# A hybrid encoder layer on eight cores: a held PSUM bank, work handed from VectorE to GpSimd, and key stores, residual steps and a table load at new places

## The diff under test

The bank of the key rope projection is left out of the ring until the next start of the ring, and for tiles after the first the ring spans all eight banks in the first part of the front. VectorE's key rope comes after its evacuation of the transposes. For tiles 2 to 7 the normalisation of the latents is done by GpSimd (five products; ScalarE has put the gain in), and GpSimd adds the two halves of the query rope, 128 rows at a time, after which VectorE copies them to the head rows. The four residual steps of the first layer norm (L991 writing sb_htm) are spread over the first down half instead of standing as one block. ScalarE runs a one-column Exp after the last silu of the up projection. The key and value stores are issued after the last product instead of at column block 18 (tiles 2 and on).

```diff
@@ -45,7 +45,9 @@
 C_EPS = C_IC + 64
 MASKED = -30000.0
 PAIRED = ((2, 0), (2, 1), (2, 2), (3, 0), (2, 3), (3, 1), (2, 4), (3, 2), (2, 5), (3, 3), (3, 4), (3, 5))
-NCONST = C_EPS + 1
+C_ZERO = C_EPS + 1
+RESIDUAL_AT = (("down", 0, 4, 0), ("down", 0, 5, 1), ("down", 0, 18, 1), ("down", 0, 3, 2))
+NCONST = C_ZERO + 1
 
 
 class Signals:
@@ -83,17 +85,21 @@
     def __init__(self):
         self.i, self.lo, self.hi = 0, 0, 8
         self.emptied = {}
+        self.held = None
 
     def span(self, lo, hi):
         self.lo, self.hi = lo, hi
 
     def start(self, lo, hi, i):
         self.lo, self.hi, self.i = lo, hi, i
+        self.held = None
 
     def take(self, *keys):
         i = self.i
         if i < self.lo or i >= self.hi:
             i = self.lo
+        if i == self.held:
+            i = i + 1 if i + 1 < self.hi else self.lo
         self.i = i + 1 if i + 1 < self.hi else self.lo
         return i, self.swap(i, *keys)
 
@@ -245,6 +251,7 @@
         ident = sb("ident", [128, 128], BF16)
         ones = sb("ones", [128, 128], F32)
         expo = sb("expo", [128, 1], F32)
+        warm = sb("warm", [128, 1], F32)
         poolw = sb("poolw", [128, 512], BF16)
         kmeta = sb("kmeta", [128, 8 * 128], BF16)
         vmeta = sb("vmeta", [128, 1024], BF16)
@@ -281,6 +288,7 @@
         ra, rb = sq[3], sq[4]
         cv = [cc[0][:, 0:528], cc[0][:, 528:1056], cc[1][:, 0:528], cc[2][:, 0:528], cc[1][:, 528:1056], cc[2][:, 528:1056]]
         ptmp = cv[4:6]
+        qsum = [arena[:, (14 + r) * T:(15 + r) * T] for r in range(2)]
         rec = cn[0:64, 0:2 * T].bitcast(F32)
         rec_odd = cn[0:64, 2 * T:4 * T].bitcast(F32)
         hbn = [qa[:, s * D:(s + 1) * D] for s in range(4)]
@@ -426,6 +434,8 @@
             def front1(j0):
                 if j0 == 0:
                     first_transposes()
+                else:
+                    banks.span(0, 8)
                 for j in both(j0):
                     for c2 in range(4):
                         pe.wait_ge(*S.at(("hT", "in", j, c2)))
@@ -437,6 +447,8 @@
                                 key = ("kr", j)
                                 group(key, ("krb", j), 8, lambda kc: w[:, kc * 256 + n * 128:kc * 256 + n * 128 + 64],
                                       lambda kc: xT(j, kc), size(j)[0])
+                                if j0 > 0:
+                                    banks.held = BK[key]
                             else:
                                 key = ("cq", j, ci)
                                 group(key, ("sq", j, ci), 8, lambda kc: w[:, kc * 256 + n * 128:kc * 256 + (n + 1) * 128],
@@ -751,8 +763,12 @@
                         Tt = size(j)[0]
                         p = ps[BK[("cq", j, ci)]]
                         act.wait_ge(*S.at(("cq", j, ci)))
-                        act.activation(out=own(j, mca, ca)[ci][:, 0:Tt], in_=p[:, 0:Tt], func=AF.Copy).then_inc(
-                            *S.up("act_latent", ("cqc", j, ci)))
+                        if j >= 2:
+                            act.activation(out=ca[ci][:, 0:Tt], in_=p[:, 0:Tt], func=AF.Identity, bias=cst(C_ZERO),
+                                           scale=cst(C_QG + ci)).then_inc(*S.up("act_latent", ("cqc", j, ci)))
+                        else:
+                            act.activation(out=own(j, mca, ca)[ci][:, 0:Tt], in_=p[:, 0:Tt], func=AF.Copy).then_inc(
+                                *S.up("act_latent", ("cqc", j, ci)))
                         act.activation(out=own(j, msq, sq)[ci][:, 0:Tt], in_=p[:, 0:Tt], func=AF.Square).then_inc(
                             *S.up("act_latent", ("sq", j, ci)))
                 for g in range(4):
@@ -895,6 +911,10 @@
                             silu(i, jc - 1)
                     elif tok == ("down", 0, 0, 0):
                         silu(i, NFC - 1)
+                        if i + 1 < NT:
+                            act.wait_ge(*S.at(("half", 1)))
+                            act.activation(out=warm[:, :], in_=expo[:, :], func=AF.Exp, scale=1.0).then_inc(
+                                *S.up("act_warm", ("warm", i)))
                     elif tok[0] == "front2":
                         front2(i + 1, tok[1])
                     elif tok[0] == "score" and tok[2] == 0:
@@ -1044,8 +1064,18 @@
                                                      in1=own(j, msq, sq)[q][:, 0:Tt], op0=ALU.mult, op1=ALU.mult).then_inc(
                                 *S.up("dve_latent", ("cn", j, c0 + ci)))
 
+            def place_query_rope(j, r):
+
+                dve.wait_ge(*S.at(("qadd", j, r)))
+                for n in range(4):
+                    h = 4 * r + n
+                    dve.tensor_copy(out=qa[64:96, h * T:(h + 1) * T], in_=qsum[r][32 * n:32 * n + 32, :]).then_inc(
+                        *S.up("dve_rope", ("qs", j, h)))
+
             def front2(j0, part):
                 r = part // 2
+                if j0 >= 2 and part in (2, 4):
+                    place_query_rope(j0, r - 1)
                 for j in both(j0) if part < 4 else ():
                     Tt, w = size(j)[0], step(j)
                     rope, ta, tb = own(j, mrope, ropet), own(j, msq, sq)[3], own(j, msq, sq)[4]
@@ -1053,12 +1083,16 @@
                         dve.wait_ge(*S.at(("qr", j, r)))
                         if r == 1:
                             dve.wait_ge(*S.at(("qs", j, 3)))
+                        elif j >= 2:
+                            dve.wait_ge(*S.at(("ms", j, 1)))
                         dve.tensor_tensor(out=ta[:, 0:Tt], in0=ps[BK[("qr", j, r)]][:, 0:Tt], in1=rope[:, 0:Tt], op=ALU.mult).then_inc(
                             *S.up("dve_rope", ("qra", j, r)))
                     else:
                         dve.wait_ge(*S.at(("qw", j, r)))
                         dve.tensor_tensor(out=tb[:, 0:Tt], in0=ps[BK[("qw", j, r)]][:, 0:Tt], in1=rope[:, w:w + Tt], op=ALU.mult).then_inc(
                             *S.up("dve_rope", ("qrb", j, r)))
+                        if j >= 2:
+                            continue
                         dve.wait_ge(*S.at(("qrb", j, r)))
                         for n in range(4):
                             h = 4 * r + n
@@ -1183,9 +1217,8 @@
                 center(j, "l1", s, hrow(j, s), 2)
                 spread(j, "l1", s, hrow(j, s), 2, hnorm(j, "l1", s), "dve_hb", ("hb", "l1", j, s))
 
-            def residual_l1(j):
-                for s in range(4):
-                    spread(j, "l1", s, htm[s], 2, htm[s], "dve_normed", ("nrm", "l1", j, s))
+            def residual_l1(j, s):
+                spread(j, "l1", s, htm[s], 2, htm[s], "dve_normed", ("nrm", "l1", j, s))
 
             def evacuate_l1(j):
                 Tt = size(j)[0]
@@ -1210,11 +1243,17 @@
                 for tok in ORDER[i]:
                     if tok[0] == "up" and tok[3] == 7:
                         convolve(i, tok[1], tok[2])
-                    elif tok == ("down", 0, 0, 0):
-                        residual_l1(i)
-                        dve.wait_ge(*S.at(("nrm", "l1", i, 3)))
+                    elif i == 0 and tok == ("down", 0, 0, 0):
+                        for s in range(4):
+                            residual_l1(0, s)
+                    elif i > 0 and tok in RESIDUAL_AT:
+                        if tok == RESIDUAL_AT[0]:
+                            dve.wait_ge(*S.at(("cwh", i, NFC - 1)))
+                        residual_l1(i, RESIDUAL_AT.index(tok))
                     elif tok[0] == "down" and tok[2] == NFC - 1:
                         half, s = tok[1], tok[3]
+                        if half == 0:
+                            dve.wait_ge(*S.at(("nrm", "l1", i, s)))
                         dve.wait_ge(*S.at(("down", i, s, half)))
                         h = htm[s][:, half * 512:(half + 1) * 512]
                         dve.scalar_tensor_tensor(out=h, in0=h, scalar=ALPHA, in1=ps[BK[("down", i, s, half)]][:, :],
@@ -1285,13 +1324,13 @@
                     head_end(0, tok[1])
             merge(0)
             for i in range(NT):
-                if i + 1 < NT:
-                    key_rope(i + 1)
                 if i == 0:
                     evacuate_l1(-1)
                 evacuate_l1(i)
                 if i + 1 < NT:
-                    latent_norm(i + 1)
+                    key_rope(i + 1)
+                if i == 0 and NT > 1:
+                    latent_norm(1)
                 period(i)
                 if i + 1 < NT:
                     merge(i + 1)
@@ -1394,6 +1433,21 @@
                         pool.tensor_tensor(out=s[to][:, 0:Tt], in0=s[to][:, 0:Tt], in1=s[add][:, 0:Tt], op=ALU.add).then_inc(
                             *S.up("pool_latent", ("sqadd", j) if key == "sqadd" else ("sqsum", j, key)))
 
+            def latent_norm(j, q):
+
+                pool.wait_ge(*S.at(("rms", j, q)))
+                for ci in ((0, 1, 2), (3, 4))[q]:
+                    pool.wait_ge(*S.at(("cqc", j, ci)))
```

(24 more changed lines are left out.)

## What the kernel has to compute

```python
h = layer_norm(concat(meta, x))
v_pool, c_q, c_kv, k_rope, g_logit = split(h @ w_in)          # 512, 384, 256, 32, 2048
q = rms_norm(c_q) * q_norm_g @ w_uq                           # 8 heads, 64 plain + 32 rope
q_rope, k_rope = rope(q[..., 64:]), rope(k_rope)
ckv = rms_norm(c_kv) * kv_norm_g
k_nope, v = ckv @ w_uk, ckv @ w_uv
y_mla = softmax(mask(q k^T * 96**-0.5)) v @ p_mla             # keys up to the end of the query's chunk of 64
y_pool = multiscale_pool(v_pool) @ p_pool
t = (sigmoid(g0) * y_pool + sigmoid(g1) * y_mla) @ w_out
h = layer_norm(2**0.25 * h + t)
gate, up = split(conv3(h @ w_ffn_up))                         # 2 x 2816
out = layer_norm(2**0.25 * h + (silu(gate) * up) @ w_down)
```

## Where the time went without the edit

| what | value |
|---|---|
| median of three runs | 2412.32 us (2409.16 to 2427.34) |
| the profiled execution, its own time | 2406.33 us |
| its span, slowest core | 2404.5 us (the others from 2384.4) |
| granted TensorE clock, the cores | 0.966 to 0.971 |
| TensorE busy | 2176.8 us, 91% |
| VectorE busy | 1673.9 us, 70% |
| ScalarE busy | 1311.4 us, 55% |
| GpSimd busy | 604.8 us, 25% |
| chain that ended last | PE 63%, DMA 13%, DVE 12%, issue 7%, ACT 2%, POOL 1% |

### One profiled run, no edit

The page is one execution under the profiler, slowest core; times in us unless marked ns, Lnnn a source line. Parts: engine busy times, 40 slices in busy tenths (PEclk is TensorE's granted clock), DMA queues, the critical chain, the costliest instruction groups (busy, mean ns, idle before and its releaser), DMA issues.

```text
span 2404.5 us, 38995 instructions; the slowest of 8 cores (2384.4 to 2404.5 us)
## 1 busy us (share of the span) xinstructions
PE 2176.8 (91%) x10716; PEld 1000.3 (42%) x10926; DVE 1673.9 (70%) x2140; ACT 1311.4 (55%) x2012; POOL 604.8 (25%) x910
## 2 busy tenths in 40 slices
PE   4588978979899999999999999999999999999796
PEld 2244433434344444444444444444444444444342
DVE  7656766667787878678757886478853788235685
ACT  3533636236553567347772578625788256895160
POOL 3113651124313241123202340022400134000141
PEclk9799998989899999999999999999999999999898
DMA  9786896759566345744666345563464645345442
GB/s 220 162 197 161 166 223 170 255 112 224 166 190 227 130 154 166 230 150 152 160 170 235 125 167 171 158 226 126 158 179 115 231 137 167 86 124 163 157 149 97
DMA packets 133403, 406.28 MB, mean 169 GB/s; under 512 B 15708, under 2 KB 23004, under 8 KB 133164
## 3 DMA queue, kind: packets, MB, share of 16 engines
q1 hardware_dynamic: 98288, 283.69, 37.6%
q0 software_dynamic: 31424, 113.06, 19.1%
q10 hardware_dynamic: 3488, 7.04, 1.0%
HBM read 366.30 MB, written 75.76 MB: 184 GB/s over the span
## 4 chain that ended last, share of the span: by engine, by line
PE 63%; DMA 13%; DVE 12%; issue 7%; ACT 2%; POOL 1%; DVEq 0%; another core or an unknown queue 0%; SPq 0%; ACTq 0%; POOLq 0%
PE ps L656 17%; PE ps L391 11%; PE ps L557 10%; PE ps L578 10%; PE ps L676 10%; DMA sb_wslot<-wtb 6%; DMA sb_wslot<-wts 3%; PE ps L629 3%; DVE sb_qa L1065 2%; DVE sb_cc L1203 2%; DVE sb_htm L983 2%; DMA wtb<-sb_wslot 2%; DVE sb_stat L972 1%; DVE sb_stat L973 1%; PE ps L403 1%
## 5 line engine op out<-in xcount | busy, mean ns | idle before, releaser
L656 PE MATMUL ps<-sb_hTh,sb_wslot 128*128 128x512 bf16 x2758 | 633.7, 384 | 21.1 <-DMA sb_wslot<-wts 11.7
L837 ACT ACTIVATE sb_pt<-ps 128x1024 bf16<-128x1024 f32 x576 | 573.9, 1000 | 142.7 <-PE ps L557 127.4
L676 PE MATMUL ps<-sb_wslot,sb_arena 128*128 128x512 bf16 x1357 | 458.0, 387 | 37.3 <-DMA sb_wslot<-wts 19.6
L656 PEld LDWEIGHTS ps<-sb_hTh,sb_wslot 128*128 128x128 bf16 x2816 | 275.6, 99 | 357.1 <-issue 40.1
L391 PE MATMUL ps<-sb_hTx,sb_wslot 128*128 128x512 bf16 (+1 forms) x1628 | 388.3, 383 | 33.6 <-DVE sb_cc L1022 22.2
L1203 DVE SCALAR_TENSOR_TENSOR sb_cc<-ps,sb_consts,sb_cc 128x511 f32<-128x511 f32 x352 | 262.7, 746 | 79.8 <-ACT sb_cc L878 64.7
L878 ACT ACTIVATE sb_cc<-ps,sb_consts 128x512 f32<-128x512 f32 x352 | 272.1, 778 | 77.9 <-PE ps L656 64.8
L557 PE MATMUL ps<-sb_qa,sb_kslot 96*128 96x512 bf16 x896 | 302.0, 385 | 12.2 <-ACT sb_pt L837 10.9
L1129 DVE RECIPROCAL sb_cn<-ps 64x512 f32<-64x512 f32 x56 | 188.1, 3359 | 152.8 <-PE ps L578 152.2
L1418 POOL TENSOR_TENSOR sb_arena<-sb_cc 128x512 bf16<-128x512 f32 x176 | 226.5, 1287 | 260.2 <-ACT sb_cc L886 257.9
L578 PE MATMUL ps<-sb_pt,sb_kslot 128*128 128x512 bf16 x877 | 289.8, 380 | 1.1
(11 more groups left out here) (161 smaller groups left out, 2357.7 us busy)
## 6 DMA issues: line engine op xcount, KB each, us to landing
sb_wslot<-wtb SPq DMA_DIRECT2D x362, 512.0 KB, 4.5
sb_wslot<-wts POOLq DMA_DIRECT2D x70, 512.0 KB, 9.0
wtb<-sb_wslot SPq DMA_DIRECT2D x54, 512.0 KB, 9.1
sb_kslot<-kvv SPq DMA_DIRECT2D x96, 256.0 KB, 4.9
sb_kslot<-kvk SPq DMA_DIRECT2D x96, 192.0 KB, 3.9
out<-sb_htm POOLq DMA_DIRECT2D x32, 512.0 KB, 5.7
res<-sb_xr POOLq DMA_DIRECT2D x28, 512.0 KB, 5.3
sb_htm<-res POOLq DMA_DIRECT2D x28, 512.0 KB, 7.4
```

Source lines behind the costliest of these rows:

```text
L656: ins = pe.matmul(ps[b][:, :], lhsT=wu[:, kc * 256 + br * 128:kc * 256 + (br + 1) * 128], rhs=hTh[:, kc * T:(kc + 1) * T], start=kc == 0, ...
L676: ins = pe.matmul(ps[b][:, :], lhsT=arena[:, kc * T + s * 128:kc * T + (s + 1) * 128], rhs=wd[kc // 4][:, (kc % 4) * 512:(kc % 4 + 1) * 51 ...
L837: act.activation(out=pt[k % NP][:, 0:W], in_=ps2[1 + k % 2][:, 0:W], func=AF.Exp, scale=ATTN_SCALE).then_inc(*S.up("act_exped", ("p", j, k)))
```

## Timing with the edit

The edit saved 3.5% of the run time.

| | before | changed |
|---|---|---|
| ratio of undisturbed runs, 95% interval | 1 | 0.9652 (0.9592 to 0.9712) |
| lowest run | 2409.16 us | 2327.53 us |
| profiled execution, its own time | 2406.33 us | 2332.15 us |
| its span, slowest core | 2404.5 us | 2330.6 us (the others from 2299.1) |
| granted TensorE clock, the cores | 0.966 to 0.971 | 0.974 to 0.983 |

The ratio on 2416.59 us, the median of the runs of before, is 84 us. The plain median of the changed kernel, 2420.11 us, says nothing, as some of its runs had one die at a clock of 0.83 to 0.90; the ratio leaves those out.

A forecast was written before the change was run, and what follows sets the result against it. The prediction took TensorE to bound the kernel, busy for 2176.8 of 2404.5 us, with only its waits to gain. Its terms summed as 2412 - 22 - 8 - 5 + 4 = 2381 us, 1.3% faster, range 2360 to 2402 us.

The forecast's parts named there:

- The wait for the key rope bank: Start of each period's front: holding the bank out of an eight-bank ring gives nearly all 22 us of TensorE's waits.
- VectorE's backlog: First column blocks: moving latent products and rope sums off VectorE removes waits of 6.0 and 3.5 us; 8 us gained.
- Table load and residual steps: Scores waiting for exponentials: early table load and spread residual steps take 5 of 13.1 us; key stores give no gain.
- A charge of 4 us for GpSimd: New stalls from GpSimd's latent products and rope sums, between halo columns and products on which silu hangs: 4 us lost.
- Only waits are to be had: Whole kernel: TensorE is busy for 2176.8 of 2404.5 us, so only its waits can be gained.
- The way to a slower kernel: Convolutions: VectorE and GpSimd wait in order, 8 us a period, 48 us over six, giving 2425 us; slower by over 1%: 0.08.

The follow-up runs named there:

- the bank part alone: Kernel before with eight banks in the first front's ring, key rope bank held out, key rope after the transposes' evacuation; 0.9937 (0.9904 to 0.9970).

## Looking back

### Why the prediction was wrong: the direction held, three terms were too small

The main cause of the 84 us (ratio 0.9652) is that TensorE no longer waits at the two joints of each period, the front before the up projection and the step into the down projection, nor in between for VectorE's convolutions. Periods 2 to 6 fell from 1488.4 to 1432.4 us: 22.2 us in the front, 12.0 us in the up stage, 23.6 us in the step (the first 60 weight loads of the down projection and the first scores); attention and merge stayed within 2.1 us. Of these 56 us, 40 are waits on one core and 14 the lower clock. The forecast was a gain of 31 us (from 2412 to 2381 us, at most down to 2360); its sum was 22 + 8 + 5 - 4.

- *The wait for the key rope bank, 22 us.* The mechanism was right: with only the bank part taken back, 15.0 us of that wait returned on one core in five periods, and the kernel went from a ratio of 0.9652 to 0.9759. The size was wrong in two ways. The front fell by 34.1 us over the kernel, not 22: the time that TensorE spent at 1.2 GHz in the fronts fell with the waits, in periods 2 to 6 from 13.7 us to none, and at half the work that is 7 us on top of 15.7 us of waits. And the term did not stand by itself: the bank part alone, on the kernel before, gave 15 us, since TensorE came some 4 us sooner to a VectorE that was not ready, and the up stage grew by 12.4 us in five periods.
- *VectorE's backlog, 8 us.* The up stage fell by 15.6 us over the kernel. The rows for the backlog, 6.0 and 3.5 us of waits, showed what it cost when TensorE came late. With the bank free it costs more: with the products and sums given back to VectorE the up stage took 89.3 to 89.9 us a period instead of 84.4, 25.5 us in five periods. Bank and relief alone give 9.5 and 10.9 us in front and up, together 34.2; the prediction added them as if they were independent.
- *Table load and residual steps, 5 us, and nothing for the key stores.* This was the largest miss. The step into the down stage fell by 31.2 us over the kernel. Taken back one at a time in the changed kernel, the stores cost 12.9 us, the table load 10.3 and the residual block 5.7 in five periods (they overlap: the step fell by 23.6 in all). The prediction read the wait of 13.1 us for exponentials, but not the 16.1 us for which the down projection waited for weights, and so gave the stores no gain. They had 58.6% of the DMA engines' time in the 8 us where the down weights were fetched, and such a load landed in 8.0 us instead of 3.7; with only the stores put back it took 8.6 us again.
- *A charge of 4 us for GpSimd.* No such cost was seen. GpSimd took 1.41 us for each latent product, 1.27 for each rope sum, and is busy 27% of the span instead of 25%. TensorE's waits in periods 2 to 6 have no row for GpSimd on the core looked at, and in the up stage of these periods it has no wait at all.
- *Only waits are to be had.* The prediction held that TensorE's waits were all there was to gain, and had no term for the clock. In periods 2 to 6 the time at 1.2 GHz fell from 32.3 to 3.8 us, worth 14 us.
- *The way to a slower kernel*, VectorE and GpSimd waiting for each other in order over six periods, did not happen: the up stage got shorter, 84.4 us a period against 86.5 to 87.6 before, and VectorE copies the four head rows of a rope sum in 1.30 us, where four sums took 3.79 us.

### What to carry to other kernels

Cut two traces at the same instructions and compare stretch by stretch. A wait that is taken away pays in full only if the next engine in the chain is ready earlier too, so an earlier start and a lighter neighbour are to be costed together, not as a sum. Read every row of the bound engine's waits at a joint, transfers too: a store that nobody waits for can still be what delays the load that somebody waits for, and here nothing was seen to be lost by issuing it some 15 us later.

### What the runs showed of the hardware

- *A wait can cost more than its length.* The front fell by 22.2 us in five periods on waits of 15.7 us; the time at the lower clock in it fell from 13.7 us to none, and there weight loads follow at 426 ns instead of 216. It was seen with shorter waits too: with VectorE's work given back, the up stage had one wait of at most 2.1 us and about two of at most 0.7 us a period, 16.2 us in five periods, and 13.7 us at the lower clock.
- *The lower clock does not go by the waits of its own stage alone.* Before the change the step into the down stage had 20.8 us of waits and 13.7 us at 1.2 GHz in five periods; with the bank part alone it had 19.0 us of waits and 39.3 us at 1.2 GHz. So the same waits cost more clock when the ones ahead of them stood elsewhere.
- *A store on one queue slows a load on another.* A 512 KB weight load landed in 3.1 to 4.7 us in the changed kernel and in 6.6 to 9.2 us when 1.8 MB of key and value stores were issued 5 to 7 us before the first down load (all cores, periods 2 to 6).
- *A tiny GpSimd operation can be stretched by VectorE.* The 128x4 halo step took 1.16 us beside a VectorE step that reads two float32 tiles of 1024 columns from SBUF, and 0.20 us otherwise. The Trainium skill, "SBUF — State Buffer", section "Who interferes with whom", says that a VectorE instruction with two SBUF inputs contends with a GpSimd instruction that reads SBUF; here both do, and the trace agrees. The convolution steps, which read one operand from PSUM, ran beside the same halo step at 0.20 us. Each was seen on all eight cores, 64 and 693 times in the kernel with the residual block.
- *What stayed open.* The bank part alone made the step into the down stage 7.4 us longer in five periods, though it changes nothing there. Its waits did not grow, and the 25.6 us more at 1.2 GHz are worth 13 us, so the clock is what made it longer; why the clock stays low for longer there is not shown. The bank part is two edits, the ring with its held bank and the later place of VectorE's key rope, and the relief of VectorE is two, the latent products and the rope sums; no run parts them.
